# Two transformer blocks on one core: first attention by pairs of heads, residues of the mixing weights by VectorE

### Which function is being tuned?

```python
def moba_attention(q, k, v, bias_hb):      # heads 0 to 7; 256 tokens are one block
    s_own = einsum('bhqd,bhjd->bhqj', qc, k_own) * dh ** -0.5
    s_own = s_own + bias_hb[:, t5_bucket(dist)][None]
    s_own = where(dist >= 0, s_own, -inf)
    p = softmax(s_own)
    return einsum('bhqj,bhjd->bhqd', p, v_own)

def swa_attention(q, k, v, bias_hb, sinks):  # heads 8 to 15; window of 128, 2 k/v heads
    s = where(allowed, einsum(q, k_band) * dh ** -0.5 + bias, -inf)
    p = softmax(concatenate([s, sink]))[..., :-1]
    return einsum('bkgnqj,bknjd->bkgnqd', p, v_band)

mod = silu(c) @ w_ada + b_ada                # 6 x 1024 modulation values of the first block
z = rms_norm(x, norm_mix_g) @ w_in_2         # the mixing product of the second block
qk = silu(centred_dwconv(z[..., :1024], conv_w, conv_b))
```

### What was edited?

The residues of the mixing slots go from POOL to DVE; POOL keeps those of the gates. The first attention is done in pairs of heads: one bias addition and one pair of maxima per pair, matmuls of the two heads (partitions 0 to 63 and 64 to 127) issued in turn, weighing of pair p-2 first, then an `ada` step, the scores of pair p+1, the turning of pair p-1 and a second `ada` step. The two score banks and the two turning banks then hold one pair each, and logits and probabilities are double buffered by pairs.

```diff
-BY_POOL = [g for g in SPLIT if G_MIX2 <= g < G_UP]
+BY_POOL = [g for g in SPLIT if G_GATES2 <= g < G_UP]
...
-            def score(h):
...
+            def score_pair(p):
...
+                if p >= 1:
+                    pe.wait_ge(logit_set, p)
+                for late in range(2):
+                    for h in (2 * p, 2 * p + 1):
+                        r, q, k, _ = heads_qkv(h)
+                        if late:
+                            mm = nc.tensor.matmul(PS[:, h % 2, S:S + P], q[:, 0:P], k[:, 0:P], start=True, stop=True)
+                        else:
+                            nc.tensor.matmul(PS[:, h % 2, 0:S], q[:, P:S], k[:, :], start=True, stop=True)
+                mm.then_inc(scored, 1)
+
+            def turn_pair(p):
...
+                pe.wait_ge(probs_set, p + 1)
+                if p >= 1:
+                    pe.wait_ge(probsT_set, 2 * p)
...
+            def weigh_pair(p):
...
+                pe.wait_ge(probsT_set, 2 * p + 2)
+                if p >= 2:
+                    pe.wait_ge(att_split, p - 1)
+                for late in range(2):
+                    for h in (2 * p, 2 * p + 1):
+                        r, _, _, c = heads_qkv(h)
+                        o = PS[r:r + HD, 4 + p % 2, :]
...
+            score_pair(0)
+            for p in range(HEADS // 2 + 2):
+                if p >= 2:
+                    weigh_pair(p - 2)
+                if p < HEADS // 2:
+                    ada(G_ADA12 + 2 * p, 2 * p % 8, 6 + p // 4)
+                if p + 1 < HEADS // 2:
+                    score_pair(p + 1)
+                if 1 <= p <= HEADS // 2:
+                    turn_pair(p - 1)
+                if p < HEADS // 2:
+                    ada(G_ADA12 + 2 * p + 1, (2 * p + 1) % 8, 6 + p // 4)
...
+            for p in range(HEADS // 2 + 3):
+                if p < HEADS // 2:
+                    s = att_s[:, 2 * p:2 * p + 2, :]
+                    L = att_logits[:, p % 2, :, :]
+                    dve.wait_ge(scored, p + 1)
+                    if p >= 2:
+                        dve.wait_ge(exp_set, p - 1)
+                    V.scalar_tensor_tensor(L, PS[:, 0:2, 0:384], HD ** -0.5, biasm[:, 2 * p:2 * p + 2, :], ALU.mult, ALU.add)\
                         .then_inc(logit_set, 1)
...
+                    V.tensor_reduce(s[:, :, 0], L[:, :, 0:S], AX_X, ALU.max, negate=True)
+                    last = V.tensor_reduce(s[:, :, 1], L[:, :, S:384], AX_X, ALU.max, negate=True)
...
+                if 1 <= p <= HEADS // 2:
+                    g = p - 1
...
+                    dve.wait_ge(exp_set, g + 1)
...
+                    for h in range(2):
+                        V.tensor_scalar(Pr[:, h, 0:S], Pr[:, h, 0:S], s[:, h, 6:7], None, ALU.mult)
+                        last = V.tensor_scalar(Pr[:, h, S:384], Pr[:, h, S:384], s[:, h, 7:8], None, ALU.mult)
+                    last.then_inc(probs_set, 1)
...
+                if p >= 3:
+                    att_residue(p - 3)
...
             residue_tile(T3, hT, 1)
+            residue_slot(dve, V, G_MIX2 + 1)
...
                 if i % 2:
+                    if i + 2 < N_MIX2:
+                        residue_slot(dve, V, G_MIX2 + i + 2)
                     continue
...
                 last.then_inc(mix_out[0], 1)
+                if i + 2 < N_MIX2:
+                    residue_slot(dve, V, G_MIX2 + i + 2)
...
+            for p in range(HEADS // 2 + 2):
+                if p < HEADS // 2:
+                    act.wait_ge(negmax_set, p + 1)
+                    if p >= 2:
+                        act.wait_ge(probs_turned, 2 * p - 2)
+                    for h in range(2):
+                        s, L, Pr = att_s[:, 2 * p + h, :], att_logits[:, p % 2, h, :], probs[:, p % 2, h, :]
+                        N.activation(Pr[:, 0:S], L[:, 0:S], ACT.Exp, bias=s[:, 0:1], accum_out=s[:, 2:3])
+                        last = N.activation(Pr[:, S:384], L[:, S:384], ACT.Exp, bias=s[:, 1:2], accum_out=s[:, 3:4])
...
+                if 1 <= p <= HEADS // 2:
+                    g = p - 1
+                    if g >= 1:
+                        act.wait_ge(weighed, g)
+                    for h in range(2):
+                        act.wait_ge(probs_turned, 2 * g + h + 1)
```

More of the change, by code:

```diff
@@ L192, in build_program @@
         sinkbc = sb("sinkbc", [P, 8])
+        sinkneg = sb("sinkneg", [P, 8])
         relb = sb("relb", [BUCKETS, HEADS])
@@ L222, in build_program @@
         modrow = view(15232, 3, 512)
-        probs = work[:, 0, 0:768].rearrange("p (b n) -> p b n", b=2)
-        probsT = work[:, 1, 0:768].rearrange("p (b n) -> p b n", b=2)
+        att_logits = hT[:, :, :].rearrange("p k s -> p (k s)")[:, 0:1536].rearrange("p (b h n) -> p b h n", b=2, h=2)
+        probs = work[:, :, :].rearrange("p t d -> p (t d)")[:, 0:1536].rearrange("p (b h n) -> p b h n", b=2, h=2)
+        probsT = logits
         zpad = view(0, 8, S + 4)
@@ L279, in build_program @@
         win_out = sems("win_out_dve win_out_act")
-        kswap_in, = sems("kswap_in")
+        kswap_in, sink_turned = sems("kswap_in sink_turned")
         scored, logit_set, negmax_set, exp_set, probs_set, probs_turned, probsT_set, weighed = sems(
@@ L614, in heads_qkv @@
                 return r, qkT[r:r + HD, 8 + j // 2, :], qkT[r:r + HD, kchunk, :], W_A + kv * HD
-            def score(h):
-                r, q, k, _ = heads_qkv(h)
-                if h == 8:
+            def score_pair(p):
+                if p == 4:
                     pe.wait_ge(kswap_in, 32)
[L620 to L643, removed]
+                if p >= 1:
+                    pe.wait_ge(logit_set, p)
@@ new lines, in score_pair @@
+                for late in range(2):
[11 more added lines that the diff above has]
+                for h in range(2):
+                    pr = probs[:, p % 2, h, :]
+                    turn(PS[:, 2 + h, 0:P], pr[:, S:S + P])
+                    turn(PS[:, 2 + h, P:S], pr[:, 0:P])
+                    turn(PS[:, 2 + h, S:S + P], pr[:, P:S]).then_inc(probs_turned, 1)
@@ new lines, in weigh_pair @@
+            def weigh_pair(p):
[6 more added lines that the diff above has]
+                        o = PS[r:r + HD, 4 + p % 2, :]
+                        if late:
+                            mm = nc.tensor.matmul(o[:, P:S], v1[:, 1, c:c + HD], probsT[:, h % 2, S:S + P], start=False, stop=True)
+                        else:
+                            nc.tensor.matmul(o[:, 0:S], v1[:, 0, c:c + HD], probsT[:, h % 2, 0:S], start=True, stop=False)
+                mm.then_inc(weighed, 1)
@@ L657, in _ @@
             pe.wait_ge(modrow_set, 3)
-            pe.wait_ge(logit_set, HEADS)
+            pe.wait_ge(logit_set, HEADS // 2)
             turn_mod(1, 0)
@@ L1074, in _ @@
             dve.wait_ge(bias_copied, 1)
[L1075 to L1082, removed]
-                        .then_inc(logit_set, 1)
[L1084 to L1091, removed]
-                    dve.wait_ge(exp_set, g + 1)
[L1093 to L1099, removed]
@@ new lines, in _ @@
+            V.tensor_scalar(sinkneg[:, :], sinkbc[:, :], -1.0, None, ALU.mult).then_inc(sink_turned, 1)
+            dve.wait_ge(sink_turned, 1)
+            for p in range(HEADS // 2 + 3):
[6 more added lines that the diff above has]
+                    V.scalar_tensor_tensor(L, PS[:, 0:2, 0:384], HD ** -0.5, biasm[:, 2 * p:2 * p + 2, :], ALU.mult, ALU.add)\
+                        .then_inc(logit_set, 1)
+                    dve.wait_ge(logit_set, p + 1)
+                    V.tensor_reduce(s[:, :, 0], L[:, :, 0:S], AX_X, ALU.max, negate=True)
+                    last = V.tensor_reduce(s[:, :, 1], L[:, :, S:384], AX_X, ALU.max, negate=True)
+                    if p >= 4:
+                        then(last)
+                        last = V.tensor_tensor(s[:, :, 0:2], s[:, :, 0:2], sinkneg[:, 2 * p - 8:2 * p - 6].unsqueeze(2)
+                                               .to_broadcast([P, 2, 2]), ALU.min)
+                    last.then_inc(negmax_set, 1)
+                if 1 <= p <= HEADS // 2:
+                    g = p - 1
+                    s, Pr = att_s[:, 2 * g:2 * g + 2, :], probs[:, g % 2, :, :]
+                    dve.wait_ge(exp_set, g + 1)
+                    if g >= 4:
+                        then(V.tensor_tensor(s[:, :, 2:4], s[:, :, 2:4], s[:, :, 4:6], ALU.add))
+                    then(V.reciprocal(s[:, :, 6:8], s[:, :, 2:4]))
+                    for h in range(2):
+                        V.tensor_scalar(Pr[:, h, 0:S], Pr[:, h, 0:S], s[:, h, 6:7], None, ALU.mult)
+                        last = V.tensor_scalar(Pr[:, h, S:384], Pr[:, h, S:384], s[:, h, 7:8], None, ALU.mult)
+                    last.then_inc(probs_set, 1)
+                    if g == 4:
@@ L1100, in _ @@
                         dve.wait_ge(slots_used, used(G_ADA12 + 7))
                         V.tensor_copy(modrow[:, 1, :], PS[:, 6, :]).then_inc(modrow_set, 1)
-                if h >= 4 and h % 2 == 0:
-                    att_residue(h // 2 - 2)
```

(20 more changed lines are left out.)

### Where does the old version spend its time?

How to read it: one execution, slowest core, us unless ns; L and a number is a source line. 1 busy time by engine, 2 the same in 40 slices (tenths; PEclk the granted TensorE clock), 3 DMA queues, 4 the chain that set the end, 5 groups by cost and what they waited for, 6 DMA issues and landing times.

```text
span 1558.1 us, 17077 instructions
## 1 busy us (share of the span) xinstructions
PE 1153.9 (74%) x7468; PEld 675.3 (43%) x7468; DVE 427.1 (27%) x752; ACT 318.8 (20%) x543; POOL 120.0 (8%) x76
## 2 busy tenths in 40 slices
PE   3999999998999869966657655667556657556555
PEld 1975898987998868611113111113111113111111
DVE  2457754555796855300000000000000000000001
ACT  3336443444445444100000000000000000000001
POOL 0020000002676400000000000000000000000000
PEclk7999999999999989988778778778887778777778
DMA  9879365552654335899999999999999999999996
GB/s 366 280 291 313 101 216 189 190 189 82 190 163 136 108 148 231 326 431 432 427 432 429 428 432 430 428 431 431 429 431 430 429 431 431 426 433 429 428 433 280
DMA packets 91509, 516.44 MB, mean 331 GB/s; under 512 B 6847, under 2 KB 63658, under 8 KB 71978
## 3 DMA queue, kind: packets, MB, share of 16 engines
q1 hardware_dynamic: 86400, 508.57, 80.6%
q10 hardware_dynamic: 4106, 4.57, 0.9%
q0 software_dynamic: 928, 2.20, 0.5%
HBM read 514.12 MB, written 1.07 MB: 331 GB/s over the span
## 4 chain that ended last, share of the span: by engine, by line
DMA 49%; PE 39%; DVE 9%; ACT 2%; issue 1%; POOL 0%; ACTq 0%; SPq 0%; DVEq 0%; POOLq 0%
DMA expert_ring<-in_w_up_e 28%; DMA expert_ring<-in_w_gate_e 11%; DMA expert_ring<-in_w_down_e 9%; PE PS L489 8%; PE PS L490 7%; PE PS L491 7%; PE PS L915 6%; DVE arena L1231 2%; PE PS L940 2%; PE PS L483 2%; PE PS L890 2%; DMA ring<-in_w_ada 1%; PE PS L562 1%; DVE wR L359 1%; PE PS L530 1%
## 5 line engine op out<-in xcount | busy, mean ns | idle before, releaser
L915 PE MATMUL PS<-expert_ring,xeT 128*32 128x512 f32 x2048 | 352.9, 854 | 236.4 <-DMA expert_ring<-in_w_up_e 118.7
L915 PEld LDWEIGHTS PS<-expert_ring,xeT 128*32 128x32 f32 x2048 | 82.1, 149 | 505.3 <-issue 241.3
L1474 DVE TENSOR_TENSOR expert_rows<-expert_rows,PS 128x512 f32<-128x512 f32 x16 | 11.0, 688 | 820.0 <-PE PS L915 820.0
L489 PE MATMUL PS<-hR,wR 128*128 128x256 f32 x648 | 188.1, 290 | 20.6 <-DVE wR L359 16.2
L940 PE MATMUL PS<-expert_ring,expert_rows 128*32 128x512 f32 x1024 | 144.9, 706 | 68.5 <-DMA expert_ring<-in_w_down_e 59.7
L351 ACT ACTIVATE wR<-ring 128x1024 fp32r<-128x1024 f32 (+2 forms) x146 | 146.2, 1050 | 199.8 <-PE PS L491 199.8
L490 PE MATMUL PS<-hR,wR 128*128 128x256 f32 x648 | 186.2, 287 | 0.0
L491 PE MATMUL PS<-hR,wR 128*128 128x256 f32 x648 | 186.1, 287 | 0.0
L359 DVE TENSOR_TENSOR wR<-ring,wR 128x1024 fp32r<-128x1024 f32 x104 | 122.5, 1222 | 93.8 <-ACT wR L351 93.8
L489 PEld LDWEIGHTS PS<-hR,wR 128*128 128x128 f32 x648 | 127.6, 197 | 23.4 <-issue 23.1
L490 PEld LDWEIGHTS PS<-hR,wR 128*128 128x128 f32 x648 | 127.5, 197 | 0.0
(11 more groups left out here) (256 smaller groups left out, 1123.2 us busy)
## 6 DMA issues: line engine op xcount, KB each, us to landing
expert_ring<-in_w_gate_e SPq DMA_DIRECT2D x32, 4096.0 KB, 42.7
expert_ring<-in_w_up_e SPq DMA_DIRECT2D x32, 4096.0 KB, 43.2
expert_ring<-in_w_down_e SPq DMA_DIRECT2D x64, 2048.0 KB, 43.3
ring<-in_w SPq DMA_DIRECT2D x32, 1024.0 KB, 5.3
ring<-in_w_in SPq DMA_DIRECT2D x31, 1024.0 KB, 5.8
ring<-in_w_ada SPq DMA_DIRECT2D x24, 1024.0 KB, 7.7
ring<-in_w_out SPq DMA_DIRECT2D x8, 1024.0 KB, 7.2
arena<-bias_scratch POOLq DMA_DIRECT2D x16, 128.0 KB, 6.5
```

The costliest lines, as they stand in the source:

```text
L489: nc.tensor.matmul(o, first[0], second[0], start=start, stop=False, skip_group_check=onto)
L915: mm = nc.tensor.matmul(PS[32 * j:32 * j + 32, kind // 2, :], xeT[:, e // GROUP % 2, k, own], w[:, 512 * j:512 * (j + 1)], start=(k == 0), ...
```

### What were the times without the change?

| what | us |
|---|---|
| time, median of 3 runs | 1564.58 (1559.74 to 1565.35) |
| the profiled execution's own time | 1559.87 |
| its span in the profile | 1558.1 |
| attention loop, last product of the input projection to last residue | 97.5 to 150.0 |
| mixing product, first split slot to last slot | 391 to 476 |
| PE idle between 395 and 480 | 8.6, of which 2.7 after the last mixing slot |
| routing and experts, DMA busy | 641 to the end |

### What was predicted before the run?

The prediction took PE (TensorE) to set the attention stage and, once residues moved, the mixing product, with DMA-bound experts behind. Gains of 6.5 us and 8 us summed to 14.5 us, so 1550 us, range 1543 to 1559.

### What happened to the run time?

Faster: a run takes 1.4% less time than it did.

| what | before | after |
|---|---|---|
| time, median of 4 runs, us | 1564.38 (1559.74 to 1565.35) | 1541.25 (1539.45 to 1543.38) |
| ratio after to before | | 0.9861, 95% interval 0.9846 to 0.9876 |
| the profiled execution's own time | 1559.87 | 1543.38 |
| its span | 1558.1 | 1541.0 |
| attention loop, last copy of the input projection to last modulation copy | 52.3 | 39.5 |

The kernel takes 23.1 us less. The two traces differ by only 17.1 us, since the traced execution of before took 4.5 us less than the median of its kernel and that of after 2.1 us more, the slowest of its four. Of the stages, attention gives 52.3 - 39.5 = 12.8 us, the mixing product 9.3 and the norm ahead of it 1.9; 4.0 are lost between attention and the MLP in this execution.

The account below looks back on a forecast made before the run.

Parts of the forecast that it names:

- 6.5 us for attention: First attention: the net gain forecast from doing heads in pairs, eight pairs saving 9.8 us less about 3 for filling and draining.
- Both scores and both weighings of a pair at the price of one each: Attention, TensorE: two heads' matmuls cost what one head's did, taking about 1.7 us from a pair's 6.22 and leaving 4.5.
- I expect 5.0 us per pair, not 4.5: Attention: VectorE's work per pair and the round through ScalarE's copies need about 4.5 us each, so a pair takes 5.0.
- filling and draining by pairs costs about 3: Attention loop: working by pairs costs about 3 us in filling and draining, against the 9.8 us that eight pairs save.
- 9.8 less 3: Attention: eight pairs save 9.8 us, filling and draining cost about 3, which the forecast wrote as net 6.5 us.
- The mixing product gives back 8 us: Mixing product: with residues on VectorE, its total becomes about 58 us, under TensorE's 75, and 8 us come back.
- 6 us of TensorE idle inside the stage: Mixing product: TensorE, which should set the stage, idles 6 us waiting for GpSimd's residues and through the congestion with VectorE.
- some 1.5 us of low clock: Mixing product: TensorE loses some 1.5 us to a granted clock of 0.85 in one stretch.
- 2.7 us behind the last slot that stay: End of the mixing product: the 2.7 us behind the last slot are ScalarE's and are not won back.
- The way to a slower kernel: Attention: single pairs of banks stop overlap, a pair costs 8.9 us, attention grows 21 us, kernel 1578 us; slower: chance 0.05.
- Everything behind merely starts sooner: After the mixing product: everything is a chain into DMA-bound experts that only starts sooner.

### Why the prediction had the direction and missed the size

The forecast was 1550 us, between 1543 and 1559, by a sum of 6.5 us for attention and 8 us for the mixing product. Measured was 1541.25 us, 23.1 us less than before. The main cause is the attention half: with attention by pairs alone the kernel took 13.2 us less (1548.18 against 1561.35 us), with the residues moved alone 9.3 us less (1552.04). Against the forecast's terms attention gave 6.7 us more and the mixing product 1.3 us more.

**"Both scores and both weighings of a pair at the price of one each."** Right, and it is the main cause. TensorE set the attention loop before (3.11 us per head, busy 23.83 of 24 us) and after (4.45 us per pair). A pair's scores take 0.85 us, as one head's did. When the two heads of a pair were only moved to either side of an `ada` step (a product with the modulation weights that uses the whole array), with all else by pairs, a pair took 6.07 us, the loop 50.1 us instead of 39.5 and the kernel 1552.59 us instead of 1541.25: 10.6 of the loop's 12.8 us are this overlap. The order inside a pair does not matter: with all matmuls of one head ahead of those of the other the kernel took 1539.54 us. The Trainium skill's page "TensorE: Matmul & The Clock Gate", section "The mechanism", says that matmuls in different tiles of the array overlap; the runs agree (0.85 us for the scores of two heads queued side by side, 0.85 us each when apart).

**"I expect 5.0 us per pair, not 4.5", and "filling and draining by pairs costs about 3".** These are the steps that failed. The sum of TensorE's own pieces, 4.5 us, was at hand and was right (4.45 measured); the half microsecond on top, for VectorE and for the round through ScalarE's copies, came from no row that showed a wait. Both had slack: VectorE, taken at 4.5 us per pair, was busy 19.36 of 24 us, which is 3.6 us per pair, and TensorE had no gap from 108 to 130 us. Eight pairs at 4.45 instead of 5.0 us are 4.4 us, and filling and draining cost 8 x 1.77 - 12.8 = 1.4 us instead of 3. Together 6.0 of the 6.3 us that separate 6.5 from the loop's 12.8; the last 0.3 us are a slip of the sum, as 9.8 less 3 is 6.8.

**The mixing product gives back 8 us.** Measured 9.3 us in the stage and 1.9 us in the norm ahead of it, by the traces; with the residues moved alone the kernel took 9.3 us less by its medians. The forecast had 6 us of TensorE idle inside the stage, some 1.5 us of low clock, and 2.7 us behind the last slot that stay. The idle time fell by 6.0 us (8.6 to 2.6) and the 2.7 us stayed, as said; TensorE's busy time fell by 3.4 us, of which the granted clock, 0.98 before and 1.00 after, makes an estimated 0.02 x 87.2 = 1.7 us; the rest of the 3.4 is not assigned. The mechanism was right as far as it went: with GpSimd given idle subtractions at the same points of the changed kernel it took 37 us more, though nobody waited for them, and with three of the five steps of each convolution left out of the old kernel the stage fell from 87.2 to 81.2 us and ScalarE's wait for it from 24.6 to 3.3. So about two thirds of the stage's loss was this round: a GpSimd operation holds VectorE's convolution up, ScalarE's silu waits for it, the next rounding stands behind the silu in ScalarE's queue, and GpSimd's residue and TensorE come last. The other third is open between GpSimd's own slowness and the stretching that is left. What the sum left out is that the first residue of GpSimd ran beside the norm: one VectorE subtraction on the chain took 3.96 us there and 1.23 us after. The Trainium skill's page "SBUF — State Buffer", section "SBUF: two separate sides", calls the port pair that VectorE and GpSimd share an exclusive lock, held for a whole instruction; the trace agrees: that subtraction ended 1.1 us after GpSimd's did.

**The way to a slower kernel**, a loop that does not overlap, since scores and turnings have a single pair of banks each, at 8.9 us per pair, did not occur: a pair took 4.45 us and its chain has no wait. What kept it away was not tested.

**Everything behind merely starts sooner.** Right: from the identity matmuls ahead of the last product to the end it took 963.9 us before and 964.6 after. The stretch between attention and the MLP is the exception: 44.2 us before and 48.2 in the trace after, where TensorE ran some 10 us at 1.2 GHz after it had idled. With attention alone changed that stretch was 44.0 us and with the other order of matmuls 44.2, so the long stay at 1.2 GHz is not in every execution of the change. With the residues alone moved the clock did not fall there and the stretch took 42.7 us; whether attention by pairs makes the fall likelier stays open, and with it an estimated 1.4 us of the kernel's time (44.1 less 42.7).

### What carries over to other kernels?

Where a stage is bound by TensorE and its matmuls use half of the array's rows or columns, look for two that lie in different halves and queue them next to each other; when an operation that uses the whole array stood between them, the two cost twice as much. Where the busy rows show which engine sets the stage, take its sum of pieces as the forecast, and add a margin only for a wait that a row shows. Before work is given to GpSimd beside VectorE, look at the maximum and not the median of VectorE's lines: here the price was paid by whoever stood behind them in another engine's queue.

### What did the runs show of the hardware?

- Two matmuls in the one half of the array, queued ahead of two in the other half, overlap as well as when they alternate: the four records of 64x256 took 0.64 us in the chain in one order and 0.63 in the other. With all matmuls of one head first in the program, the trace starts the second head's 64x256 before the first head's 64x128: between the two halves the starts did not follow the program.
- VectorE operations on SBUF that met a running GpSimd operation were stretched until about its end (one ended 0.1 us and one 1.1 us after it): convolution steps of 486 ns became up to 3697, residues of 1220 ns up to 4453. VectorE's copies out of PSUM beside the same GpSimd operations kept their 0.68 us. GpSimd's cheap-looking idle subtractions, 26 of them with a mean of 2.7 us, cost the kernel 37 us.
- The stay at 1.2 GHz behind a short idle stretch of TensorE differed between executions of nearly the same program behind the same 0.7 and 1.5 us of idle time, some 4 us in one and 10 in another; the difference is worth about 4 us of kernel time. In another program with the same 1.5 us the clock did not fall.
